# A last scatter ahead of the branch, expert outputs copied by VectorE, and an output written by halves

## The chip, the cores and the metric

The kernel runs on one core of one Trainium2 chip. The metric is the time of one execution on the device in microseconds; the median of several runs is compared. The profiled execution is one more execution, taken with the hardware profiler; its span goes from its first to its last instruction.

## The reference

One decoder layer over 256 tokens of width 1024: gated token mixers (dilated window attention and a short convolution), cross-attention over 256 memory tokens, and an expert layer, each added to the residual stream h, then a final RMSNorm. What matters here is the expert layer and the end:

```
logits = u @ router_w + router_b               # u = rms_norm(h), 32 experts
top_logit, top_idx = top_k(logits, 4); top_w = softmax(top_logit)
# for each expert e, over the tokens that chose it:
gate = min(x @ w_eg[e] + b_eg[e], 7)
lin  = clip(x @ w_eu[e] + b_eu[e], -7, 7)
hdn  = gate * sigmoid(1.702 * gate) * (lin + 1)
y    = hdn @ w_ed[e] + b_ed[e]
h   += sum over a token's experts of top_w * y
out  = rms_norm(h, norm_final)
```

## The kernel before

The engines' programs are written out by hand, one block for each engine, and are held together by semaphores only: an instruction waits for a count and raises another one. Each engine runs its own program in order. There is no planner.

*Experts.* Each of the 32 experts has 64 places for tokens (SLOTS). Its weights, 12.6 MB in fp32, come in six loads of 2 MB on SP's queue (load_expert), into eight places that are used in turn; a load waits until the matmuls that read the place before it are done. TensorE loops over eight groups of four experts (expert_body, w from 0 to 3): the gate matmuls into bank 4 (wide), the gathering of a later pair's tokens into bank 6 (gather), the up matmuls into bank 5, the scatter of the expert before (add_rows), the transposes of hdn and of the scatter weights, and the down matmuls into bank 7. VectorE clamps and multiplies (expert_body in its block) and builds the 0/1 matrices that pick tokens; ScalarE takes the sigmoid, copies the transposed hdn, the transposed scatter weights, and the expert's output from bank 7 to y_sb.

*The scatter.* The residual h lies in banks 0 to 3 (two for each tile of 128 tokens). add_rows multiplies spreadT (a token's weight at its place) by y_sb and adds into these banks. An expert's output is added during the next expert. Ahead of the first expert, y_sb holds the down biases of all experts and the scatter weights hold all top_w, so that the same step adds the biases.

*Further rounds.* If an expert has more than 64 tokens, all experts run again for the places beyond. VectorE computes the number of rounds, rounds_i, ahead of the expert loop; each engine loads it into a register (value_load) and branches (If) behind the loop, over the code of the further rounds. With these inputs there is one round: the trace has 32 experts.

*The end.* TensorE's last scatter, add_rows(final=True), stands behind its branch, so that it also follows a last further round:

```python
            last_rows(E)
            pe.wait_ge(s_rounds, 1)
            rounds = pe.value_load(rounds_i[0:1, 0:1], min_val=1, max_val=T // SLOTS)
            with pe.If(rounds > 1):
...
            add_rows(final=True)
```

It raises s_sum once for each tile of tokens. ScalarE, which has loaded the table of the square root, then takes the sum of squares of each tile (L989) and its root (L992); VectorE computes the variance (L1349), the reciprocal (L1352) and the scaled output (L1353, 128x1024 out of two banks); SP stores each tile (L420).

Of the kernel before, what the change touches and what calls it, by code (L numbers as in the profile page):

```python
# [41 lines left out]
ALU = mybir.AluOpType  # L42
# [3 lines left out]
P = 128  # L46
T, D = 256, 1024
TT = T // P
# [8 lines left out]
E, TOPK, FF = 32, 4, 1024  # L57
# [49 lines left out]
def build(nc, io):  # L107
    ctx = ExitStack()
    with ctx:
# [3 lines left out]
        def sem(name):  # L113
            return ctx.enter_context(nc.semaphore(name))
# [100 lines left out]
        y_sb = region(512)  # L215
# [13 lines left out]
        outp = normed  # L229
        g_fin = flat_v[:, 2 * MH * T:2 * MH * T + D]  # L230
# [3 lines left out]
        def bank(b, lo=0, n=512):  # L234
            return ps[:, b * 512 + lo:b * 512 + lo + n]

        sumsq, var, std, rstd = (small[:, 2 * k:2 * k + 2] for k in range(4))
# [50 lines left out]
        s_spr, s_sprt, s_sprT = sem("spread_ready"), sem("spread_turned"), sem("spreadT_ready")  # L288
        s_ht, s_hT, s_y, s_ysb, s_sum = (sem(n) for n in (
            "hdn_turned", "hdnT_ready", "y_ready", "y_copied", "sum_updated"))  # L290
        s_out = sem("out_ready")
        s_store = sem("out_stored")

        FREE = 1
        GATHERS = E + 2
# [52 lines left out]
        def _(sp):  # L348
# [67 lines left out]
                        for w in range(4):  # L416
                            load_expert(sp, w, 4 * i + w, eight_before(E * r + 4 * i + w))
            for tt in range(TT):
                sp.wait_ge(s_out, tt + 1)
                sp.dma_start(io["out"][tt * P:(tt + 1) * P, :], outp[:, tt, :]).then_inc(s_store, 16)  # L420
            sp.wait_ge(s_store, 16 * TT)


        @block.gpsimd
# [34 lines left out]
        def _(pe):  # L459
# [87 lines left out]
            with pe.Fori(0, PAIRS // 2) as ii:  # L547
                for q in range(2):
                    i = 2 * ii + q
# [160 lines left out]
            def add_rows(final=False):  # L710

                for tt in range(TT):
                    for half in range(2):
                        rs = slice(half * SLOTS, (half + 1) * SLOTS)
                        last = nc.tensor.matmul(bank(2 * tt + half), spreadT[rs, tt, :], y_sb[rs, :],  # L715
                                                start=False, stop=False, skip_group_check=True)
                    if final:
                        last.then_inc(s_sum, 1)
# [26 lines left out]
            def last_rows(count):  # L745

                pe.wait_ge(s_sprT, FREE + count)
                pe.wait_ge(s_ysb, FREE + count)
# [13 lines left out]
            with pe.Fori(0, E // 4) as i:  # L762
                for w in range(4):
                    expert_body(w, i, 4 * i + w + 1, 4 * i + w + 2, 2 * i + w // 2 + 2, 4 * i + w + 1)
            last_rows(E)
            pe.wait_ge(s_rounds, 1)
            rounds = pe.value_load(rounds_i[0:1, 0:1], min_val=1, max_val=T // SLOTS)
            with pe.If(rounds > 1):
                with pe.Fori(1, rounds) as r:
                    pe.wait_ge(s_pick, PICKS * r + 1)  # L770
                    gather(0)
                    pe.wait_ge(s_xg, GATHERS * r + 1)
                    gather(1)
                    with pe.Fori(0, E // 4) as i:
                        for w in range(4):
                            expert_body(w, E // 4 * r + i, E * r + 4 * i + w + 1, GATHERS * r + 4 * i + w + 2,
                                        PICKS * r + 2 * i + w // 2 + 2, BIAS_SELECTORS * r + 4 * i + w + 1)
                    last_rows(E * r + E)
            add_rows(final=True)


        @block.scalar
        def _(act):
            act.nop().then_inc(s_evac, 2)
            act.nop().then_inc(s_ysb, FREE)

            def load_sqrt_table():

# [176 lines left out]
            def expert_body(count):  # L965
                act.wait_ge(s_g, count)
                nc.scalar.activation(act_s, act_g, ACT.Sigmoid, scale=ALPHA).then_inc(s_sig, 1)  # L967
                act.wait_ge(s_ht, count)
                nc.scalar.copy(hdnT, bank(6).rearrange("p (j s) -> p j s", j=4)).then_inc(s_hT, 1)  # L969
                act.wait_ge(s_sprt, FREE + count)  # L970
                nc.scalar.copy(spreadT, bank(4, 0, TT * P).rearrange("p (a t) -> p a t", a=TT)).then_inc(s_sprT, 1)
                act.wait_ge(s_y, count)
                nc.scalar.copy(y_sb, bank(7)).then_inc(s_ysb, 1)  # L973

            with act.Fori(0, E // 2) as i:
                for u in range(2):
# [3 lines left out]
            with act.If(rounds > 1):  # L980
                with act.Fori(1, rounds) as r:
                    with act.Fori(0, E // 2) as i:
                        for u in range(2):
                            expert_body(E * r + 2 * i + u + 1)

            load_sqrt_table()
            for tt in range(TT):
# [8 lines left out]
        def _(dve):  # L996
# [20 lines left out]
            def gained(k, dst, gain):  # L1017

                for tt in range(TT):
# [3 lines left out]
                                            gain.rearrange("p (c o) -> p c o", o=1).to_broadcast([P, DC, P]),  # L1023
                                            ALU.mult).then_inc(s_xT, 1)

            dve.nop().then_inc(s_scread, FREE)
            dve.nop().then_inc(s_ya, FREE)
            dve.nop().then_inc(s_conv, FREE)
# [193 lines left out]
            def picks(pair):  # L1222

                nc.vector.tensor_tensor(  # L1224
                    pick[:, :, :, :],
                    slots1.rearrange("p (a e s) -> p a e s", a=1, e=1).to_broadcast([P, TT, 2, SLOTS]),
                    place[:, :, bass.ds(2 * pair, 2)].rearrange("p a (e s) -> p a e s", s=1).to_broadcast([P, TT, 2, SLOTS]),
                    ALU.is_equal).then_inc(s_pick, 1)
# [59 lines left out]
            def spreads(e):  # L1288

                for tt in range(TT):  # L1290
                    nc.vector.tensor_scalar(spread[:, tt, :], slots2, place[:, tt, bass.ds(e, 1)],
                                            gate_w[:, tt, bass.ds(e, 1)], ALU.is_equal, ALU.mult).then_inc(s_spr, 1)
# [5 lines left out]
                                        g_moe[:, cs].rearrange("p (c o) -> p c o", o=1).to_broadcast([P, 4, 2 * SLOTS]),  # L1298
                                        ALU.mult).then_inc(s_xg, 1)

            def expert_body(e, w, count, gathers):
                dve.wait_ge(s_sprt, count)
                spreads(e)
                dve.wait_ge(s_gate, count)
                bias_selector(e + 1, (w + 1) % 2)
                nc.vector.tensor_scalar(act_g, bank(4), LIMIT, None, ALU.min).then_inc(s_g, 1)  # L1306
                dve.wait_ge(s_sig, count)
                nc.vector.tensor_tensor(act_s, act_g, act_s, ALU.mult)
                dve.wait_ge(s_up, count)
                ins = nc.vector.tensor_scalar(act_l, bank(5), -LIMIT, LIMIT, ALU.max, ALU.min)  # L1310
                ins.then_inc(s_lin, 1)
                dve.wait_ge(s_lin, count)
                nc.vector.scalar_tensor_tensor(out=hdn, in0=act_l, scalar=1.0, in1=act_s, op0=ALU.add, op1=ALU.mult)\
                    .then_inc(s_hdn, 1)
                take_gathered(gathers, 1 - w // 2, w % 2)

            def first_pair(gathers):
                bias_selector(0, 0)
                take_gathered(gathers + 1, 0, 0)
                take_gathered(gathers + 2, 0, 1)  # L1320
                picks(1)

            first_pair(0)
            with dve.Fori(0, E // 4) as i:
                for w in range(4):
                    expert_body(4 * i + w, w, 4 * i + w + 1, 4 * i + w + 3)
                    if w % 2:
                        picks(2 * i + w // 2 + 2)
            dve.wait_ge(s_rounds, 1)
            rounds = dve.value_load(rounds_i[0:1, 0:1], min_val=1, max_val=T // SLOTS)  # L1330
            with dve.If(rounds > 1):
                with dve.Fori(1, rounds) as r:

                    dve.wait_ge(s_pick, PICKS * r)
                    nc.vector.tensor_scalar(place[:, :, :], place[:, :, :], -float(SLOTS), None, ALU.add)\
                        .then_inc(s_route, 1)
                    dve.wait_ge(s_route, r)
                    picks(0)
                    first_pair(GATHERS * r)
                    with dve.Fori(0, E // 4) as i:  # L1340
                        for w in range(4):
                            expert_body(4 * i + w, w, E * r + 4 * i + w + 1, GATHERS * r + 4 * i + w + 3)
                            if w % 2:
                                picks(2 * i + w // 2 + 2)

            dve.wait_ge(s_gfin, 16)
            for tt in range(TT):
                dve.wait_ge(s_sq, TT * 4 + tt + 1)
                nc.vector.tensor_scalar(var[:, tt:tt + 1], sumsq[:, tt:tt + 1], 1.0 / D, EPS, ALU.mult, ALU.add)\  # L1349
                    .then_inc(s_var, 1)  # L1350
                dve.wait_ge(s_std, 4 + tt + 1)
                link(nc.vector.reciprocal(rstd[:, tt:tt + 1], std[:, tt:tt + 1]))  # L1352
                nc.vector.scalar_tensor_tensor(out=outp[:, tt, :], in0=bank(2 * tt, 0, D), scalar=rstd[:, tt:tt + 1],  # L1353
                                               in1=g_fin, op0=ALU.mult, op1=ALU.mult).then_inc(s_out, 1)


_IN = ("x", "mem", "norm_mix", "w_in", "conv_w", "w_branch_attn", "w_branch_conv", "w_gate", "b_gate", "w_out",
# [24 lines left out]
```

## Time and profile before

| what | value |
|---|---|
| median of 3 runs | 1357.95 us (1357.87 to 1358.22) |
| profiled execution, its own time | 1361.22 us |
| its span | 1359.3 us |
| mean granted clock of TensorE | 0.989 |
| TensorE busy with matmuls | 1269.2 us (93%) |
| VectorE, ScalarE busy | 373.3 us (27%), 289.2 us (21%) |
| moved by DMA | 467.27 MB, mean 344 GB/s |

The engines run side by side, so the busy times overlap and don't add up to the span. Matmuls are pipelined and their ends are modelled. In the rows below L12 is line 12 of the kernel; PE is TensorE's matmuls, PEld its weight loads, DVE is VectorE, ACT ScalarE, SP SyncE, and a name with q (PEldq, DVEq) is that engine's sequencer, which runs waits, register instructions and branches. An fp32 matmul shows as two instructions.

### The profile page before, as it was taken

How to read it: one execution, taken by the hardware profiler on the slowest of the kernel's cores; microseconds unless marked ns; L12 is line 12 of the kernel's file. 1: busy time of each engine (PE TensorE's matmuls, PEld its weight loads, DVE VectorE, ACT ScalarE, POOL GpSimd, SP SyncE). 2: the span in 40 equal slices, each digit the busy share in tenths (PEclk: the TensorE clock that was granted, in tenths of full speed). 3: DMA queues.
4: the chain of work that ended last, by engine and by line, in shares of the span. 5: the costliest groups of instructions: out<-in, count | busy, mean ns of one | idle time of the engine just before them, and what ended most of it. 6: DMA issues, size and time to landing. Idle time of an engine off the chain costs nothing.

```text
span 1359.3 us, 17441 instructions
## 1 busy us (share of the span) xinstructions
PE 1269.2 (93%) x7261; PEld 709.1 (52%) x7261; DVE 373.3 (27%) x589; ACT 289.2 (21%) x420; POOL 15.6 (1%) x30
## 2 busy tenths in 40 slices
PE   6999999999989999999999999999999899999896
PEld 5999999999945333333333333333333333333332
DVE  4445555667452111111111111111211111111111
ACT  4444545554440011000110101000001010001001
POOL 0000000010000000000000000000000000000000
PEclk9999999999997999999999999999999999999998
DMA  9654344285654999999999999999999999999993
GB/s 331 197 185 150 116 138 154 93 273 177 254 230 163 417 427 428 431 426 431 426 430 428 429 427 429 429 427 431 426 431 426 430 428 429 428 429 430 427 431 160
DMA packets 85474, 467.27 MB, mean 344 GB/s; under 512 B 4580, under 2 KB 58148, under 8 KB 60868
## 3 DMA queue, kind: packets, MB, share of 16 engines
q1 hardware_dynamic: 84980, 465.66, 84.0%
q0 software_dynamic: 320, 0.66, 0.2%
q8 instruction: 22, 0.36, 0.1%
q10 hardware_dynamic: 144, 0.52, 0.1%
q14 instruction: 8, 0.07, 0.0%
HBM read 465.77 MB, written 1.05 MB: 343 GB/s over the span
## 4 chain that ended last, share of the span: by engine, by line
PE 57%; DMA 36%; DVE 4%; issue 2%; ACT 1%; DVEq 0%; SPq 0%; ACTq 0%
PE ps L702 25%; PE ps L495 22%; DMA ring<-in_w_exp_up 16%; DMA ring<-in_w_exp_gate 15%; DMA slot<-in_w_exp_up 3%; DMA slot<-in_w_exp_gate 3%; PE ps L686 2%; PE ps L530 1%; PE ps L648 1%; PE ps L734 1%; DVE xg L1297 1%; DVE gates L1310 1%; PE ps L581 1%; ACT gates L969 1%; PE ps L511 1%
## 5 line engine op out<-in xcount | busy, mean ns | idle before, releaser
L702 PE MATMUL ps<-ring,xg 128*64 128x512 f32 x1536 | 348.0, 597 | 23.8 <-DMA ring<-in_w_exp_gate 18.5
L702 PEld LDWEIGHTS ps<-ring,xg 128*64 128x64 f32 x1536 | 103.2, 136 | 237.3 <-issue 181.6
L495 PE MATMUL ps<-xT_hi,cut 128*128 128x256 f32 x1024 | 187.3, 283 | 4.1 <-DVE xT_lo L1036 4.1
L702 PE MATMUL ps<-ring,gates 128*64 128x512 f32 x768 | 171.5, 595 | 11.0 <-ACT gates L969 11.0
L495 PEld LDWEIGHTS ps<-xT_hi,cut 128*128 128x128 f32 x1024 | 159.4, 190 | 4.5 <-ACT cut L826 4.5
L1044 DVE TENSOR_TENSOR cut<-ring,cut 128x1024 fp32r<-128x1024 f32 x108 | 128.0, 1228 | 73.8 <-ACT cut L826 73.6
L1232 DVE TENSOR_SCALAR bias_of<-const 128x128 fp32r<-128x128 f32 x33 | 9.5, 286 | 485.7 <-PE ps L702 485.7
L495 PE MATMUL ps<-xT_lo,cut 128*128 128x256 f32 x512 | 128.1, 282 | 0.0
L826 ACT CAST cut<-ring 128x1024 fp32r<-128x1024 f32 x108 | 107.8, 1049 | 81.9 <-PE ps L495 79.2
L702 PEld LDWEIGHTS ps<-ring,gates 128*64 128x64 f32 x768 | 53.3, 137 | 112.3 <-issue 95.7
L495 PEld LDWEIGHTS ps<-xT_lo,cut 128*128 128x128 f32 x512 | 97.4, 190 | 0.0
L969 ACT COPY gates<-ps 128x512 f32<-128x512 f32 x32 | 18.8, 586 | 344.8 <-PE ps L734 344.8
L1310 DVE TENSOR_SCALAR gates<-ps 128x512 f32<-128x512 f32 x32 | 22.1, 692 | 230.1 <-PE ps L702 230.1
L967 ACT ACTIVATE gates<-gates 128x512 f32<-128x512 f32 x32 | 20.2, 632 | 265.5 <-DVE gates L1306 265.5
L715 PE MATMUL ps<-gates 64*128 64x512 f32 x264 | 67.4, 630 | 5.1 <-issue 5.1
L686 PE MATMUL ps<-pick,nh_hi 128*128 128x128 f32 x272 | 66.6, 288 | 2.0 <-DVE pick L1224 1.2
L686 PEld LDWEIGHTS ps<-pick,nh_hi 128*128 128x128 f32 x272 | 53.7, 197 | 28.3 <-issue 27.3
L973 ACT COPY gates<-ps 128x512 f32<-128x512 f32 x32 | 18.8, 586 | 221.8 <-PE ps L702 221.8
L702 PE MATMUL ps<-slot,xg 128*64 128x512 f32 x256 | 58.2, 596 | 7.8 <-DMA slot<-in_w_exp_gate 6.2
L686 PE MATMUL ps<-pick,nh_lo 128*128 128x128 f32 x272 | 64.9, 282 | 0.0
L702 PE MATMUL ps<-qk,xg 128*64 128x512 f32 x256 | 61.1, 621 | 0.0
L686 PEld LDWEIGHTS ps<-pick,nh_lo 128*128 128x128 f32 x272 | 54.0, 198 | 0.0
(201 smaller groups left out, 1173.9 us busy)
## 6 DMA issues: line engine op xcount, KB each, us to landing
ring<-in_w_exp_gate SPq DMA_DIRECT2D x48, 2048.0 KB, 33.0
ring<-in_w_exp_up SPq DMA_DIRECT2D x48, 2048.0 KB, 35.4
ring<-in_w_exp_down SPq DMA_DIRECT2D x48, 2048.0 KB, 34.5
ring<-in_w_in SPq DMA_DIRECT2D x30, 1024.0 KB, 5.2
qk<-in_w_exp_gate SPq DMA_DIRECT2D x8, 2048.0 KB, 32.1
slot<-in_w_exp_gate SPq DMA_DIRECT2D x8, 2048.0 KB, 34.4
qk<-in_w_exp_up SPq DMA_DIRECT2D x8, 2048.0 KB, 35.4
slot<-in_w_exp_up SPq DMA_DIRECT2D x8, 2048.0 KB, 35.4
```

Source lines behind the costliest of these rows:

```text
L495: last = nc.tensor.matmul(bank(b, j * T, T), s_, m_, start=(c == 0 and wp + xp == 0), stop=(c == DC - 1 and wp == 1))
L511: nc.tensor.matmul(ps[:, 2 * 512 + g * T:2 * 512 + (g + 1) * T], stage_q[:, u, g, P:T], qk[:, 1, g, bass.ds(i, 1), :], start=True, stop=True)
L530: last = nc.tensor.matmul(bank(7, 256 + tt * HD, HD), probT[:, b0 + g * kts + kt, :], v[:, g, kt, bass.ds(2 * HD * i + u * HD, HD)], start ...
L686: last = nc.tensor.matmul(bank(6, c * 2 * SLOTS, 2 * SLOTS), part[:, tt, cs], pick[:, tt, :, :], start=(tt == 0 and part is nh_hi), stop=( ...
L702: last = nc.tensor.matmul(bank(b)[half * SLOTS:(half + 1) * SLOTS, :], w0(part, j), rows(s)[:, j, half * 512:(half + 1) * 512], start=(row ...
L715: last = nc.tensor.matmul(bank(2 * tt + half), spreadT[rs, tt, :], y_sb[rs, :], start=False, stop=False, skip_group_check=True)
L826: nc.scalar.copy(cut[:, k, 0, cs, :], src[:, cs, :]).then_inc(s_hi, 1)
L967: nc.scalar.activation(act_s, act_g, ACT.Sigmoid, scale=ALPHA).then_inc(s_sig, 1)
L969: nc.scalar.copy(hdnT, bank(6).rearrange("p (j s) -> p j s", j=4)).then_inc(s_hT, 1)
L973: nc.scalar.copy(y_sb, bank(7)).then_inc(s_ysb, 1)
L1044: nc.vector.tensor_tensor(cut[:, k, 1, cs, :], src[:, cs, :], cut[:, k, 0, cs, :].bitcast(F32), ALU.subtract).then_inc(s_lo, 1)
L1310: ins = nc.vector.tensor_scalar(act_l, bank(5), -LIMIT, LIMIT, ALU.max, ALU.min)
```

## The change

TensorE runs add_rows(final=True) ahead of the branch, and again at the end of each further round; a further round therefore begins with rows of zeros in y_sb, which VectorE writes (s_yzero). The copy of an expert's output from bank 7 to y_sb moves from ScalarE to VectorE: copy_y(count) stands in the next expert's body behind spreads(), and once behind the loop for the last expert. The first expert has none before it, so VectorE's first round of four experts is written out ahead of the loop (first=True), and the loop runs from 1 to 8. ScalarE waits for s_sum at the end of a further round. The last scaling is done in halves of 512 columns, each half is stored by itself, and s_out and s_store count halves.

```diff
@@ SP
             for tt in range(TT):
-                sp.wait_ge(s_out, tt + 1)
-                sp.dma_start(io["out"][tt * P:(tt + 1) * P, :], outp[:, tt, :]).then_inc(s_store, 16)
-            sp.wait_ge(s_store, 16 * TT)
+                for half in range(2):
+                    cs = slice(half * 512, (half + 1) * 512)
+                    sp.wait_ge(s_out, 2 * tt + half + 1)
+                    sp.dma_start(io["out"][tt * P:(tt + 1) * P, cs], outp[:, tt, cs]).then_inc(s_store, 16)
+            sp.wait_ge(s_store, 16 * 2 * TT)
@@ TensorE
             last_rows(E)
+            add_rows(final=True)
             pe.wait_ge(s_rounds, 1)
             rounds = pe.value_load(rounds_i[0:1, 0:1], min_val=1, max_val=T // SLOTS)
             with pe.If(rounds > 1):
                 with pe.Fori(1, rounds) as r:
+                    pe.wait_ge(s_yzero, r)
...
                     last_rows(E * r + E)
-            add_rows(final=True)
+                    add_rows(final=True)
@@ ScalarE
-            act.nop().then_inc(s_ysb, FREE)
...
-                act.wait_ge(s_y, count)
-                nc.scalar.copy(y_sb, bank(7)).then_inc(s_ysb, 1)
...
+                    act.wait_ge(s_sum, TT * (r + 1))
@@ VectorE
+            dve.nop().then_inc(s_ysb, FREE)
...
+            def copy_y(count):
+
+                dve.wait_ge(s_y, count)
+                nc.vector.tensor_copy(y_sb, bank(7)).then_inc(s_ysb, 1)
+
-            def expert_body(e, w, count, gathers):
+            def expert_body(e, w, count, gathers, first=False):
                 dve.wait_ge(s_sprt, count)
                 spreads(e)
+                if not first:
+                    copy_y(count - 1)
                 dve.wait_ge(s_gate, count)
...
-            with dve.Fori(0, E // 4) as i:
+            for w in range(4):
+                expert_body(w, w, w + 1, w + 3, first=(w == 0))
+                if w % 2:
+                    picks(w // 2 + 2)
+            with dve.Fori(1, E // 4) as i:
                 for w in range(4):
                     expert_body(4 * i + w, w, 4 * i + w + 1, 4 * i + w + 3)
                     if w % 2:
                         picks(2 * i + w // 2 + 2)
+            copy_y(E)
             dve.wait_ge(s_rounds, 1)
...
                     picks(0)
+                    dve.wait_ge(s_sum, TT * r)
+                    nc.vector.memset(y_sb, 0.0).then_inc(s_yzero, 1)
                     first_pair(GATHERS * r)
...
+                    copy_y(E * r + E)
...
-                nc.vector.scalar_tensor_tensor(out=outp[:, tt, :], in0=bank(2 * tt, 0, D), scalar=rstd[:, tt:tt + 1],
-                                               in1=g_fin, op0=ALU.mult, op1=ALU.mult).then_inc(s_out, 1)
+                for half in range(2):
+                    cs = slice(half * 512, (half + 1) * 512)
+                    nc.vector.scalar_tensor_tensor(out=outp[:, tt, cs], in0=bank(2 * tt + half), scalar=rstd[:, tt:tt + 1],
+                                                   in1=g_fin[:, cs], op0=ALU.mult, op1=ALU.mult).then_inc(s_out, 1)
```

The first four experts of a further round are written out in the same way, with E * r and GATHERS * r in the counts.

## Rows read from the trace of the kernel before

**Rows 1.** Page, part 2: busy tenths of the DMA engines in 40 slices.
```profile
DMA  9654344285654999999999999999999999999993
```

**Rows 2.** DMA view, 540 to 1300 us: queue, packets, MB, share of 16 engines.
```profile
q1 hardware_dynamic: 22357, 325.64, 100.6%
```

**Rows 3.** Groups by line, 540 to 1300 us: busy us, mean ns, then idle before.
```profile
L702 PE MATMUL ps<-ring,xg 128*64 128x512 f32 x1280 | 290.6, 598 | 22.2 <-DMA ring<-in_w_exp_gate 17.2 <-DMA ring<-in_w_exp_up 5.0
...
L702 PE MATMUL ps<-slot,xg 128*64 128x512 f32 x208 | 47.3, 597 | 7.5 <-DMA slot<-in_w_exp_gate 6.2 <-DMA slot<-in_w_exp_up 1.3
```

**Rows 4.** Timeline, 1340 to 1360 us: start, us, what, idle before it.
```profile
1340.49 3.60 PE L702 MATMUL ps<-slot,gates 128*64 128x512 f32 x16
...
1344.14 0.59 ACT L973 COPY gates<-ps 128x512 f32<-128x512 f32 x1 [6.91 <-PE ps L702]
1345.23 1.28 ACT L789 ACT_TABLE_LOAD   x1 [0.50 <-issue]
...
1349.18 3.79 PE L715 MATMUL ps<-gates 64*128 64x512 f32 x8 [5.09 <-issue]
...
1351.31 1.02 ACT L989 ACTIVATE qk<-ps 128x1024 f32<-128x1024 f32 x1 [4.58 <-PE ps L715]
...
1352.53 0.15 DVE L1349 TENSOR_SCALAR small<-small 128x1 f32<-128x1 f32 x1 [16.67 <-ACT qk L989]
...
1354.96 1.28 DVE L1353 SCALAR_TENSOR_TENSOR qk<-ps,small,v 128x1024 f32<-128x1024 f32 x1
```

**Rows 5.** By line, sequencer instructions: ns min/median/max, first and last start.
```profile
L766 PEldq EVENT_SEMAPHORE  x1: 4827/4827/4827, 1339.9 to 1339.9; - x1
L767 PEldq TENSOR_LOAD <-rounds_i x1: 480/480/480, 1344.8 to 1344.8; - x1
L768 PEldq COMPARE_BRANCH  x1: 3444/3444/3444, 1345.7 to 1345.7; - x1
L980 ACTq COMPARE_BRANCH  x1: 54/54/54, 1345.1 to 1345.1; - x1
L1330 DVEq TENSOR_LOAD <-rounds_i x1: 552/552/552, 1334.7 to 1334.7; - x1
L1331 DVEq COMPARE_BRANCH  x1: 56/56/56, 1335.6 to 1335.6; - x1
```

**Rows 6.** DMA view: first 1345.5 to 1347 us, then 1336.75 to 1336.8 us.
```profile
q8 instruction: 1, 0.02, 4.5%
...
q14 instruction: 1, 0.01, 47.5%
```

**Rows 7.** Windows: length, busy PE, PEld, DVE, ACT, POOL, granted clock, DMA, GB/s.
```profile
1345.00:1346.00 1.00, 0.00 (x0) 0.00 (x0) 0.00 (x0) 0.77 (x1) 0.00 (x0) 1.00 0.00 0
1346.00:1347.00 1.00, 0.00 (x0) 0.00 (x0) 0.00 (x0) 0.71 (x2) 0.00 (x0) 0.57 0.07 16
...
1298.60:1327.90 29.30, 27.02 (x130) 10.10 (x128) 4.17 (x8) 2.08 (x4) 0.00 (x0) 1.00 1.01 429
```

**Rows 8.** Timeline, 1333 to 1337 us, the last expert behind its up matmuls.
```profile
1333.39 1.99 PE L715 MATMUL ps<-gates 64*128 64x512 f32 x8
1333.51 0.69 DVE L1310 TENSOR_SCALAR gates<-ps 128x512 f32<-128x512 f32 x1 [7.39 <-PE ps L702]
1334.23 0.69 DVE L1313 SCALAR_TENSOR_TENSOR gates<-gates 128x512 f32<-128x512 f32 x1
...
1334.85 0.68 DVE L1297 TENSOR_TENSOR xg<-ps,g_moe 128x512 f32<-128x512 f32 x1
...
1335.58 0.75 PE L734 MATMUL ps<-const,gates 128*128 128x128 f32 x4 [0.20 <-DVE xg L1297]
...
1336.85 0.38 ACT L971 COPY gates<-ps 128x256 f32<-128x256 f32 x1
```

**Rows 9.** DMA: GB/s in 40 slices of 1356.2 to 1359.4 us; issues, us to landing.
```profile
GB/s 358 461 358 461 307 0 0 0 0 0 0 358 358 461 358 461 358 461 358 461 358 461 358 461 358 461 358 103 0 0 0 0 0 0 0 0 0 0 0 0
...
out_h<-qk SPq DMA_DIRECT2D x2, 512.0 KB, 2.6
...
ring<-in_w_in SPq DMA_DIRECT2D x30, 1024.0 KB, 5.2
```

More of the change, by code:

```diff
@@ L290, in build @@
             "hdn_turned", "hdnT_ready", "y_ready", "y_copied", "sum_updated"))
+        s_yzero = sem("y_zeroed")
         s_out = sem("out_ready")
@@ L1338, in _ @@
                     picks(0)
+                    dve.wait_ge(s_sum, TT * r)
+                    nc.vector.memset(y_sb, 0.0).then_inc(s_yzero, 1)
                     first_pair(GATHERS * r)
-                    with dve.Fori(0, E // 4) as i:
+                    for w in range(4):
+                        expert_body(w, w, E * r + w + 1, GATHERS * r + w + 3, first=(w == 0))
+                        if w % 2:
+                            picks(w // 2 + 2)
+                    with dve.Fori(1, E // 4) as i:
                         for w in range(4):
```

## The prediction

> **What bounds the kernel now.** I read the page's second part first, for the shape of the run: from a third of the span to the end the DMA engines are 90% busy or more, and only the last of the 40 slices is slack [rows 1]. The DMA view of the expert stage says with what: from 540 to 1300 us one queue, SP's, moves 325.64 MB, and its packets fill the engines; no instruction packet and no other queue shows there [rows 2]. The groups of TensorE in the same stretch show the other side: its matmuls on gathered rows waited for weights 22.2 us and 7.5 us [rows 3], together 29.7 us over some 26 experts, or 1.14 us an expert. So the expert stage goes at the pace of the weights, TensorE has a little over a microsecond to spare in each expert, and work moved between ScalarE and VectorE there should not show.
>
> The end is different. The last weights have landed, and from about 1337 us everything is a chain of latencies. The timeline of the last microseconds is therefore the view that decides [rows 4]: the last wide matmuls (L702) of the last expert, ScalarE's copy of the expert's output to y_sb (L973), then 5.09 us in which TensorE does nothing, the last scatter (L715), ScalarE's sum of squares (L989), VectorE's variance, reciprocal and scaling, and two stores. What fills the 5.09 us is in the view by line, which also shows the sequencers' own instructions [rows 5]. TensorE waits 4827 ns for the copy (L766), until 1344.75. Then it loads the round count (480 ns) and branches (L768), and this one branch takes 3444 ns, from 1345.7 to 1349.15. ScalarE's and VectorE's branches on the same number take 54 and 56 ns (L980, L1331). An instruction packet lands in the time of TensorE's branch [rows 6], so I read it as the engine waiting for the code that it jumps to.
>
> The granted clock adds to it: it falls from 1.00 to 0.57 within the slice 1346 to 1347 while TensorE idles [rows 7], so the scatter that follows runs at the lower level (1.2 GHz): eight matmuls in 3.79 us [rows 4], where the same eight in the loop took 1.99 us [rows 8].
>
> **The change part by part.**
>
> *Scatter ahead of the branch.* The 5.09 us go, save for the copy that they must still wait for. The last wide matmul ends at 1344.10 and the copy can start at 1344.14, as now [rows 4].
>
> *The copy on VectorE.* ScalarE takes 0.59 us [rows 4]. The trace has no plain copy by VectorE of a bank; the nearest rows are its operations that read a bank of 128x512 in fp32, 0.68 to 0.69 us [rows 8]. Bounds 0.59 and 0.69, and I take 0.68. y_sb is ready at 1344.14 + 0.68 = 1344.82, and TensorE starts 0.05 us after that, as it starts 0.05 us after VectorE's end in the loop (the gathered rows end at 1334.85 + 0.68 = 1335.53, the transposes start at 1335.58 [rows 8]). Scatter from 1344.87 instead of 1349.18: 4.31 us.
>
> *The scatter's own time.* TensorE has then idled 0.77 us, and the clock was still at its full level for a microsecond and more after 1344.87 [rows 7]. Today the sum of squares starts 2.13 us after the scatter (1351.31 against 1349.18). At the loop's pace that is 2.13 x 1.99 / 3.79 = 1.12 us. That saves 1.01 us; the lower bound is nothing, if the clock falls early. The second token tile never binds: its sum of squares waits for ScalarE, not for TensorE.
>
> So the sum of squares starts at 1344.87 + 1.12 = 1345.99 instead of 1351.31: **5.32 us**.
>
> *ScalarE.* Without the copy it is free after the scatter weights at 1336.85 + 0.38 = 1337.23 [rows 8]; its round count, branch and table load (1.28 us [rows 4]) then lie under the last wide matmuls, which run to 1344.10. Even with a stall like TensorE's it would be ready near 1343.
>
> *VectorE's own branch* moves from under that cover into the tail. Today it loads the round count at 1334.7 and is past the branch at 1335.66 [rows 5], 17 us before it is wanted. Now it can begin only when the copy is handed over, 1344.14, and is past the branch at about 1345.2. The first variance is wanted when the first sum of squares is done, 1.22 us after its start (1352.53 against 1351.31 [rows 4]), at 1347.21. So 2.0 us of cover hide it, as long as its branch stays near 56 ns.
>
> *The copies in the loop.* 31 of them move from ScalarE to VectorE, behind spreads() and ahead of the wait for the gate bank. Behind the copy in VectorE's queue stand the bias selector and the first clamp, which wait for that bank anyway; the next user of y_sb is TensorE's scatter after the up matmuls. The cover is VectorE's idle time (4.17 us busy in one expert's 29.3 us [rows 7]). Nothing. Without that cover each would cost 0.68 us, 21 us in all. The peeled first round of four bodies and the zeroing for further rounds add only code: the loop runs once over 32 experts, so nothing behind the branch is executed.
>
> *Halves at the end.* Two VectorE operations on 512 columns in place of one on 1024. In the loop operations of this size start 0.62 us apart and last 0.69 [rows 8], so a tile takes 1.31 instead of 1.28: +0.03 us each, +0.06 for two. The last store moves 512 KB; in its stretch the packets fill slices 12 to 28 of 0.08 us, 1.36 us [rows 9]. Half of it takes 0.68, but the half before it, given out 0.62 us earlier, still has 0.06 us to go: 0.62 us less. The upper bound for the gain is 0.68, the lower nothing, if a store's time does not shrink with its size (2.6 us from issue to landing for 512 KB, 5.2 us for 1024 KB loads in 1 KB rows [rows 9]). Net **0.56 us**. SP issues four stores instead of two, 0.35 us each, inside VectorE's spacing.
>
> Sum: 5.32 + 0.56 = 5.88 us. The profiled execution spans 1359.3 us, so 1353.4, and its own time goes from 1361.22 to 1355.3. The median of the runs, 1357.95, lies 3.27 us under that execution; I take the same difference off it: 1352.07, say **1352.1 us**.
>
> **The rivals.**
>
> *VectorE's branch stalls like TensorE's.* The code that it jumps over roughly doubles, from one loop of four expert bodies to four peeled bodies and such a loop. For it: one instruction packet lands 1.1 us after VectorE's branch today, in a queue other than TensorE's [rows 6], as if the jump had already reached the edge of what was loaded. Against it: today's branch takes 56 ns. At TensorE's price the branch ends at 1345.1 + 3.44 = 1348.55, which is 1.34 us past 1347.21: gain 4.54, **1353.4 us**. The Trainium skill, "Runtime: NRT & Kernel Launch", section "Instruction fetch mechanics", says that a taken branch to code outside the loaded window of two blocks waits until that block has been fetched, and that TensorE holds four times as much code as the other engines. TensorE's 3444 ns bear out the first half; that a jump over twice the code leaves VectorE's smaller window would by this rule be the outcome here. Chance 0.28.
>
> *The clock falls early.* The scatter runs at the lower level: 1.01 us of the gain go, **1353.1 us**. Chance 0.08.
>
> *Given back almost whole.* VectorE's jump needs two such waits in a row: past the branch at 1345.1 + 6.88 = 1351.98, 4.77 us late, gain 1.1, **1356.8 us**: no change. No row shows two in a row. Chance 0.06.
>
> *Slower.* VectorE's longer loop no longer fits what is held of its code, and on each of its seven turns a wait falls between the up matmuls and the transposes that TensorE waits for. TensorE has 4 x 1.14 = 4.6 us to spare in a turn. Two waits of 3.44 us on that path would cost (6.9 - 4.6) x 7 = 16 us, less 5.9: **1368 us**. It decides against the change from 4.6 + 5.9 / 7 = 5.4 us a turn. Against it: no instruction packet falls in 760 us of looping, TensorE's far longer loop included [rows 2]. Chance 0.04.
>
> **How the numbers follow.** The forecast has 0.54. Its own bounds are 1351.9 (copy as fast as ScalarE's, the last half's store not held up by the one before) to 1352.7 (stores gain nothing). Forecast, stall and early clock together hold 0.90; with nothing gained on the stores the stall gives 1354.0. The runs scatter by 0.35 us (1357.87 to 1358.22); 0.6 us for that, in two medians, on either side make the range 1351.3 to 1354.6. A change under 0.2%, 2.7 us, can't be told from none here. Faster by more takes in forecast, stall, clock: 0.90; within 0.2%: 0.06; slower: 0.04.
>
> **What would show it.** Right: in the changed kernel's timeline the scatter follows a VectorE copy within 0.1 us, eight matmuls in about 2 us at granted clock 1.0; TensorE's long branch comes after the scatter; VectorE's branch stays under 0.1 us and its variance follows the sum of squares within 0.1 us; the last store's packets take about 0.7 us. Wrong: a VectorE branch of microseconds ahead of the variance; instruction packets inside 540 to 1300 us; an expert period other than 29.3 us; last packets still 1.3 us long.

## The result and the profile after

The changed kernel takes 1355.38 us (median of 14 runs, 1353.01 to 1356.96), the kernel before beside it 1359.05 us (14 runs, 1357.78 to 1361.05). The ratio is 0.9971 with a 95% interval of 0.9963 to 0.9979: the change gains 2.9 to 5.0 us. It is faster, as forecast, but by less than the 5.88 us of the forecast, and 1355.38 lies 0.8 us above the range.

The timeline of the end of the changed kernel answers to [rows 4]:

```profile
1344.23 0.69 DVE L1308 COPY gates<-ps 128x512 f32<-128x512 f32 x1 [8.28 <-PE ps L705]
1345.07 1.99 PE L718 MATMUL ps<-gates 64*128 64x512 f32 x8 [0.88 <-DVE gates L1308]
1346.24 1.02 ACT L992 ACTIVATE qk<-ps 128x1024 f32<-128x1024 f32 x1 [6.98 <-PE ps L718]
...
1347.46 0.15 DVE L1372 TENSOR_SCALAR small<-small 128x1 f32<-128x1 f32 x1 [2.54 <-ACT qk L992]
...
1348.09 1.41 DVE L1378 SCALAR_TENSOR_TENSOR qk<-ps,small,v 128x512 f32<-128x512 f32 x2
...
1348.86 3.30 SPq L423 DMA_DIRECT2D out_h<-qk  x4
...
1350.02 1.41 DVE L1378 SCALAR_TENSOR_TENSOR qk<-ps,small,v 128x512 f32<-128x512 f32 x2
```

The last copy of bank 7 starts at 1344.23, nearly where it started before (1344.14), so the two ends can be laid beside each other. I call the time from the start of that copy to the end of the span the tail: 1359.3 - 1344.14 = 15.16 us before, 1354.9 - 1344.23 = 10.67 us after, 4.49 us less. TensorE no longer idles for 5.09 us, and eight matmuls take 1.99 us instead of 3.79. Three stretches make up the tail:

| stretch | before | after | gain | forecast |
|---|---|---|---|---|
| copy starts, to sum of squares starts | 7.17 | 2.01 | 5.16 | 5.32 |
| from there to the end of the scaling | 4.93 | 5.19 | -0.26 | -0.06 |
| end of the scaling, to the end of the span | 3.06 | 3.47 | -0.41 | 0.62 |
| tail | 15.16 | 10.67 | 4.49 | 5.88 |

The first stretch went as foreseen. What is missing is at the very end. The stores by line, and what they took to landing:

```profile
L423 SPq DMA_DIRECT2D out_h<-qk x4: 332/352/708, 1348.9 to 1351.5; - x4
...
DMA to landing us min/median/max: 2.1/3.0/3.1
```

Half as large, three of the four stores took longer than a whole one before (2.6 us, [rows 9]), and SP needed 708 ns to issue the last one, where the other three took 332 to 362 ns. The rate in 40 slices of 0.1 us from 1350.8 to 1354.9 says how they end:

```profile
GB/s 539 380 280 40 0 0 0 0 260 440 340 400 440 340 220 40 20 40 220 460 380 360 360 440 320 60 20 20 40 20 20 20 0 0 0 0 0 0 0 0
```

The third and the fourth store run at some 400 GB/s and then drop to 20 to 40 GB/s: a rate of about a sixteenth, one DMA engine that sends what the other fifteen have already sent. After the last store this goes on for seven slices, 0.7 us. With them the last store's packets take 1.4 us: the sign of being wrong that the prediction had named, last packets still 1.3 us long. In the same stretch lies an instruction packet of TensorE's queue, here in the DMA view of 1350.8 to 1350.85 us; its share is 121.1% of 16 engines for 0.05 us, so one engine for 0.97 us:

```profile
q8 instruction: 1, 0.02, 121.1%
```

The branches by line answer to [rows 5]:

```profile
L772 PEldq COMPARE_BRANCH  x1: 3677/3677/3677, 1346.0 to 1346.0; - x1
...
L1347 DVEq COMPARE_BRANCH  x1: 56/56/56, 1345.2 to 1345.2; - x1
```

TensorE's branch still takes over 3 us; it now does so behind the scatter, from 1346.0 to 1349.7, and the packet at 1350.8 follows it by 1.1 us. Before, the second packet of this kind fell at 1349.85, 0.7 us after the branch and five microseconds ahead of the first store's packets. VectorE's branch stays at 56 ns; as before, a packet of another queue (q14) follows it by about 1.1 us, and VectorE does not wait for it. From 540 to 1300 us there is still no instruction packet. The granted clock and one expert in the loop answer to [rows 7]:

```profile
1345.00:1346.00 1.00, 0.93 (x4) 0.55 (x6) 0.00 (x0) 0.00 (x0) 0.00 (x0) 1.00 0.00 0
1346.00:1347.00 1.00, 1.00 (x6) 0.22 (x2) 0.00 (x0) 0.76 (x1) 0.00 (x0) 1.00 0.12 25
...
1298.60:1327.90 29.30, 27.02 (x130) 10.10 (x128) 4.86 (x9) 1.49 (x3) 0.00 (x0) 1.00 1.01 429
```

The scatter has the full clock, and an expert takes the same 29.30 us with the same 27.02 us of TensorE and 429 GB/s; only the copy has changed sides (VectorE 4.17 to 4.86 us, ScalarE 2.08 to 1.49).

### The profile page after: what moved, and what is told of

Same layout as the page of the kernel before. It is cut to its first block, busy times and chain, and to the rows that moved or that the text cites. A ratio compares the mean times of both kernels' runs of the same rounds, so it can differ in the third digit from the quotient of the medians.

```text
span 1354.9 us, 17423 instructions
## 1 busy us (share of the span) xinstructions
PE 1267.9 (94%) x7261; PEld 709.5 (52%) x7261; DVE 395.8 (29%) x623; ACT 270.3 (20%) x388; POOL 15.6 (1%) x30
## 4 chain that ended last, share of the span: by engine, by line
PE 57%; DMA 36%; DVE 4%; ACT 1%; issue 1%; DVEq 0%; SPq 0%; ACTq 0%
PE ps L705 25%; PE ps L498 22%; DMA ring<-in_w_exp_up 16%; DMA ring<-in_w_exp_gate 15%; DMA slot<-in_w_exp_up 3%; DMA slot<-in_w_exp_gate 3%; PE ps L689 2%; PE ps L533 1%; PE ps L651 1%; PE ps L737 1%; DVE xg L1301 1%; DVE gates L1321 1%; PE ps L584 1%; ACT gates L973 1%; PE ps L514 1%
## 5 line engine op out<-in xcount | busy, mean ns | idle before, releaser
L973 ACT COPY gates<-ps 128x512 f32<-128x512 f32 x32 | 18.8, 587 | 345.1 <-PE ps L737 345.1
L1308 DVE COPY gates<-ps 128x512 f32<-128x512 f32 x32 | 22.1, 692 | 220.1 <-PE ps L705 220.1
```

The lines of the kernel that those rows point to most:

```text
L1308: nc.vector.tensor_copy(y_sb, bank(7)).then_inc(s_ysb, 1)
```

## The experiments

Theory A: behind its branch TensorE fetches code; one DMA engine carries it for about 1 us; since the change this falls among the output's stores, which are spread over 16 engines, and the store that ends last waits for the engine held up. Its rival, theory B: half stores cost nearly as much as whole ones by themselves. The time to the last copy moves by up to 5 us from execution to execution (1339.3 to 1344.2 us in twelve profiles, with no order among the kernels), so tails are compared, and medians beside them. Much of that play is older than the expert loop: the first expert's copy starts between 453.0 and 456.3 us, and the 31 experts behind it take 886.1 to 888.4 us. All runs:

| run | last copy at | tail | to landing, median | median us, ratio to before |
|---|---|---|---|---|
| before | 1344.14 | 15.16 | 2.6 (whole) | 1359.05 |
| changed | 1344.23 | 10.67 | 3.0 (half) | 1355.38, 0.9971 (0.9963 to 0.9979) |
| after_again | 1343.40 | 11.0 | 3.1 (half) | 1355.03, 0.9969 (0.9959 to 0.9979) |
| changed_third | 1339.29 | 11.1 | 3.2 (half) | 1354.31, 0.9968 (0.9956 to 0.9981) |
| whole_out | 1343.28 | 11.5 | 4.2 (whole) | 1354.5, 0.9968 (0.9955 to 0.9981) |
| no_pe_branch | 1343.86 | 9.6 | 2.1 (half) | 1354.35, 0.9962 (0.9950 to 0.9975) |
| early_branch_whole | 1342.70 | 10.0 | 2.6 (whole) | 1352.55, 0.9958 (0.9943 to 0.9973) |
| early_branch_halves | 1343.39 | 9.7 | 2.1 (half) | 1352.96, 0.9958 (0.9944 to 0.9972) |
| early_halves_again | 1340.61 | 9.7 | 2.0 (half) | 1352.49, 0.9954 (0.9940 to 0.9968) |
| halves_only | 1341.00 | 14.7 | 2.1 (half) | one run, 1357.61 |
| copy_only | 1343.99 | 15.6 | 2.6 (whole) | one run, 1361.48 |
| scatter_act_copy | 1340.76 | 11.1 | 3.6 (whole) | one run, 1353.66 |

**The changed kernel again.** No edit; run twice more.

> The changed kernel once more, to see which parts of its end repeat. Tail means from the start of VectorE's last copy of bank 7 to the end of the span; it was 10.7 us (1344.23 to 1354.9). If the code that TensorE fetches behind its branch holds up one DMA engine while the output is stored (theory A), the last store again ends with packets of one engine alone, about 0.7 us behind the others, and the tail is 10.7 us. If that was chance, the last packets end together and the tail is 10.0 us.

> The changed kernel beside the version with the early branch on the same chip. Theory A: some store lands in over 2.9 us, tail 10.6 to 11.0 us; median about 4 us under the kernel before.

Tails of 11.0 and 11.1 us; the stores land in up to 3.3 and 3.4 us, and SP's last issue takes 996 and 1093 ns. The lag repeats in all three profiles; it isn't chance. The stretch in which one engine runs alone behind the last store stays at 0.6 to 0.7 us; what grows is SP's last issue, behind which the last store's packets begin later. The code packet's own time grows too: 0.97, 1.18 and 1.41 us of one engine.

**Scaling and stores whole again.**

```diff
-                for half in range(2):
-                    cs = slice(half * 512, (half + 1) * 512)
-                    sp.wait_ge(s_out, 2 * tt + half + 1)
-                    sp.dma_start(io["out"][tt * P:(tt + 1) * P, cs], outp[:, tt, cs]).then_inc(s_store, 16)
+                sp.wait_ge(s_out, tt + 1)
+                sp.dma_start(io["out"][tt * P:(tt + 1) * P, :], outp[:, tt, :]).then_inc(s_store, 16)
```

> The changed kernel with the last scaling and the stores whole again, two in all. Theory A (one DMA engine is held up by TensorE's code, about 1 us): VectorE's scaling ends 0.26 us earlier, and the last store still ends about half a microsecond late on one engine: tail 10.5 us, within 0.3 us of the changed kernel. Theory B (half stores cost nearly as much as whole ones, 3.1 against 2.6 us to landing, whatever else moves): scaling 0.26 us earlier and 3.06 us from its end to the end of the span: tail 10.0 us.

The tail is 11.5 us: not shorter, but longer, and by more than theory A said too. The stores' rate in slices of 0.16 us from 1348.4 to 1354.8:

```profile
GB/s 0 0 0 0 0 307 384 384 384 384 358 384 384 205 0 0 179 384 384 410 410 410 410 410 256 26 26 26 26 26 26 26 26 26 0 0 0 0 0 0
...
q8 instruction: 1, 0.02, 1.8%
```

The instruction packet fell between 1349.2 and 1349.4, with the first of the stores' packets. It took 1.8 us of one engine (1.8% of 16 engines for 6.4 us). That engine then had its shares of both stores still ahead of it, and one engine ran alone for nine slices, 1.4 us. Theory B can't explain this: whole stores land in 4.2 us here and in 2.6 us before.

**No branch on TensorE.**

```diff
             last_rows(E)
             add_rows(final=True)
-            pe.wait_ge(s_rounds, 1)
-            rounds = pe.value_load(rounds_i[0:1, 0:1], min_val=1, max_val=T // SLOTS)
-            with pe.If(rounds > 1):
...
```

> The changed kernel without TensorE's branch; the further rounds on TensorE are left out, which these inputs never run. Theory A: no code is fetched at the end, the last packets of all engines end together and the tail is 10.0 us, 0.7 us less. Theory B: the tail stays at 10.7 us with stores of 3 us to landing.

The tail is 9.6 us, and no engine lags behind the half stores. No instruction packet of q8 shows at this end, where the packet of q14 is still there: so q8 is TensorE's queue. The rate in slices of 0.13 us from 1348.4 to 1353.5, and the stores by line:

```profile
GB/s 0 0 0 0 0 0 0 145 434 337 434 321 418 370 402 369 402 369 113 0 0 0 161 418 337 450 337 386 370 402 369 402 369 113 0 0 0 0 0 0
```

```profile
L423 SPq DMA_DIRECT2D out_h<-qk x4: 332/338/361, 1348.5 to 1351.1; - x4
...
DMA to landing us min/median/max: 2.0/2.1/2.1
```

No stretch with one engine alone, no long issue on SP, and half stores that land in 2.1 us: theory B is out. From the end of the scaling (1351.06) to the end of the span (1353.5) it is 2.44 us, 0.62 less than before: the forecast's own figure for the halved store. So the code fetch costs the changed kernel 10.67 - 9.64 = 1.0 us, 1.4 to 1.5 in its two repeats. Theory A's 10.0 us had only the 0.7 us of the engine that lags; the rest is SP's last issue, 333 ns here against 708, 996 and 1093. The views don't tell the DMA engines apart, so that the one that lags is the one that carried the code is argued, from the sixteenth of the rate and the packet's time.

**The branch ahead of the wait.** The load of the round count and the branch move in front of last_rows, whose waits follow them; the scatter stands once behind, as before, and further rounds take over the last rows of the round before.

```diff
-            last_rows(E)
-            add_rows(final=True)
             pe.wait_ge(s_rounds, 1)
             rounds = pe.value_load(rounds_i[0:1, 0:1], min_val=1, max_val=T // SLOTS)
             with pe.If(rounds > 1):
...
+            last_rows(E)
+            add_rows(final=True)
```

> TensorE's branch moved ahead of its wait for the last output, so that it fetches the code while the last down matmuls run; the final scatter stands behind the branch once for all rounds, the copy stays on VectorE, the stores are whole. Theory A: the branch (3.4 to 3.7 us) begins near the end of the loop, 4 us before the last matmul ends, so the scatter starts within 0.2 us of the copy; both code blocks land before the first store; tail 10.0 us. Theory B: the same 10.0 us, because the stores are whole. If the branch can only begin when the matmuls are done, the tail is over 13 us.

> TensorE's branch ahead of its wait for the last output, the copy on VectorE, scaling and stores in halves. Tail again from the start of the last copy of bank 7 to the end of the span. Theory A (the held-up DMA engine is all that was wrong with the halves): each half store lands in about 2.1 us, no engine lags, tail 9.6 us as without the branch, 0.4 us under the same kernel with whole stores (10.0). Theory B (half stores cost 3 us): tail 10.7 us.

> The version with TensorE's branch ahead of its wait, halves. Theory A: all stores land in 2.0 to 2.1 us, tail 9.7 us, so a median some 1.1 us under that of the changed kernel, within what the runs scatter.

Tails of 10.0 us with whole stores, as both theories had it, and 9.7 us twice with halves, where theory A said 9.6 to 9.7 and theory B 10.7. The branch and the copy with halves, by line and in the timeline:

```profile
L769 PEldq COMPARE_BRANCH  x1: 3808/3808/3808, 1340.1 to 1340.1; - x1
```

```profile
1343.39 0.69 DVE L1304 COPY gates<-ps 128x512 f32<-128x512 f32 x1 [8.28 <-PE ps L704]
...
1344.23 1.99 PE L717 MATMUL ps<-gates 64*128 64x512 f32 x8 [0.88 <-DVE gates L1304]
```

The branch takes as long as ever (1340.1 to 1343.9), but under the last down matmuls, whose instructions must already have been given out, since they run on beside it (to 1343.34); its second packet falls between 1344.5 and 1344.75, three microseconds before the first store is issued (1348.01). The scatter follows the copy as in the changed kernel. This keeps the code of the further rounds, which no run here executes, and has the shortest tail of the versions that do; it takes 0.9954 to 0.9958 of the time before in two comparisons. With whole stores it is 0.9958, so the medians don't tell these two apart. Against the changed kernel on the same chip it is 1352.49 against 1354.31 us, with intervals that overlap; the 1.0 to 1.4 us between them are shown by the tails.

**One part of the change alone.** Three kernels made from the one before. The third also has VectorE's first four experts written out and the zeroing for further rounds.

```diff
# halves_only
+                for half in range(2):
+                    cs = slice(half * 512, (half + 1) * 512)
...
# copy_only
-                nc.scalar.copy(y_sb, bank(7)).then_inc(s_ysb, 1)
+                nc.vector.tensor_copy(y_sb, bank(7)).then_inc(s_ysb, 1)
...
# scatter_act_copy
             last_rows(E)
+            add_rows(final=True)
             pe.wait_ge(s_rounds, 1)
```

> The kernel before with nothing but the last scaling and the stores in halves. Its code fetches are over 5 us before the stores. Theory A: landing 2.1 us, VectorE's scaling 0.26 us longer, the end 0.6 us sooner: tail 14.8 us against 15.2 before. Theory B: landing 3 us, tail 15.4 us or more.

The tail is 14.7 us, landing 2.1 us. Of the 0.46 us that it is shorter, 0.11 us lie ahead of the sum of squares, where TensorE's branch took 3332 ns instead of 3444. The scaling is 0.26 us longer and the last stretch 0.61 us shorter (2.45 against 3.06): by themselves the halves gain 0.35 us.

> The kernel before with nothing but the copy of the expert outputs on VectorE, its first four experts written out; scatter behind the branch, whole stores. The loop should keep its 29.3 us an expert, the last copy takes 0.69 instead of 0.59 us: tail 15.3 us. If the copy costs anything in the loop, the last copy starts later than the 1342.7 to 1344.2 us seen so far.

The tail is 15.6 us, 0.3 more than expected: TensorE starts 4.8 us after the copy's end, where it was 4.5. The rest of the tail is as before (8.03 against 7.99 us). The last copy starts 887.7 us after the first expert's, against 888.4 before. So the copies cost nothing in the loop, and the copy on VectorE gains nothing alone.

> The kernel before with nothing but the last scatter ahead of TensorE's branch: the copy stays on ScalarE, stores whole. ScalarE must copy, then branch and load its table: its sum of squares can start 2.6 us after the copy starts, 0.6 us later than with the copy on VectorE (2.0). Theory A: the code fetch still meets the first store, landings of about 4 us, tail near 12 us. Theory B: whole stores land in 2.6 us and the tail is 10.6 us.

The tail is 11.1 us, between the two theories: whole stores land in 3.3 to 3.9 us, so the held-up engine is there, with less of a lag than I gave it. The packet fell between 1346.75 and 1347.0, just ahead of the first store's own, so part of it was over when they came. The sum of squares starts 2.49 us after the copy's start (1343.25 against 1340.76), 0.5 later than with the copy on VectorE: that is what the copy's move is worth, once the scatter stands ahead of the branch.

## Why the prediction missed

**Right.** Of the 5.09 us, 3.44 were TensorE's branch, and with the scatter ahead of it the copy was the only thing left to wait for; the clock stayed at its full level (granted 1.00), and the sum of squares starts 5.16 us sooner (forecast 5.32). VectorE's branch, the rival that I gave 0.28, did not stall: 56 ns over about twice the code; it is over by 1345.3, and the variance starts at 1347.46. By the rule cited there I expected the jump to leave the loaded code; the branch shows no such wait, and why not is open. The loop did not notice the copies: 29.30 us an expert, in copy_only too no more than before; the rival that ended slower needed waits in every turn of that loop.

**Wrong: the step "Halves at the end", its last store.** I priced the store at 0.62 us less. By itself that is what it is: 0.62 in the kernel without the branch. In the changed kernel the stretch grew by 0.41 us, because a step moved by the change was left out of the sum. I took TensorE's branch off the path and looked no further; but it still fetches two blocks of code, and the DMA engine that carries the second one is also needed by the stores. I had such a packet in the rows [rows 6], and only asked what it did to the engine that waits for it. What it costs is 1.0 us in the profiled execution, up to 1.5 in repeats. My lower bound for the halves, nothing, was too high for the same reason.

The Trainium skill, "Runtime: NRT & Kernel Launch", section "Instruction fetch mechanics", says that each sequencer fetches its next block by DMA while it runs the current one, and that the cost of crossing into it is mostly hidden. The packet 1.1 us behind the branch agrees with the first; what hides it from TensorE does not hide it from the stores, and the kernel ends 1.0 us later.

**Mis-sized: the scaling in halves.** I added 0.06 us from operations on 512 columns that start 0.62 us apart. The same rows [rows 8] have two others 0.72 us apart, and 0.72 + 0.69 = 1.41 us is what came. The operations take 1.41 us for two halves of 512 columns against 1.28 us for one of 1024; with two tiles, and little overlap between halves, the stretch is 0.26 us longer.

**Small: the start of the scatter.** TensorE starts 0.15 us behind the copy (1344.92 to 1345.07), not 0.05; the copy takes 0.69 us, not 0.68; and the sum of squares starts 1.17 us behind the scatter, not 1.12: 0.16 us.

Together: 1.03 + 0.20 + 0.16 = 1.39 us, the whole of 5.88 - 4.49.

**The level.** I took 1357.95 us, the median of three runs within 0.35 us, as the kernel's time, and 0.6 us for scatter. Over 14 runs the kernel before has a median of 1359.05 and spans 3.3 us. With 5.88 us off that level the forecast would have been 1353.2, and with the measured tail 1354.6; the result is 1355.38. So of the miss of 3.3 us, 1.1 us is the level and 1.4 us the tail; the other 0.8 us is within the interval of the ratio. With the level right, the range would have reached 1355.7 and held the result. Its upper end already had nothing gained on the stores; with the 0.41 us lost there it would have been 1355.0, still short. What gives the time ahead of the expert loop its 3.3 us of play was not tried.

## What to carry to other kernels

An instruction that leaves the critical path doesn't leave the machine: when a slow branch is moved, ask where its code fetch lands and which transfer needs that DMA engine then. In this kernel the cheapest place for such a branch was where the engine's matmuls were already queued and it would only have waited. A short tail is best compared by the trace, from a fixed event to the end, when the runs scatter by more than the change.

## What was not expected of the hardware

One instruction packet of 0.02 MB took one DMA engine 0.97 to 1.8 us when it met the stores, and delayed the end of stores spread over 16 engines by 1.0 to 1.5 us; with the packet at the beginning of two whole stores both landed in over 4 us instead of 2.6. SP's issue of a store, 0.33 to 0.36 us otherwise, took 0.71 to 1.09 us for the fourth half store in the three profiles in which one engine lagged; with two whole stores and a lagging engine it stayed at 0.36 us. Why it grows is not shown.
